# Setup by column halves, a gate moved to its own FFN, and four unused products in a two-layer trunk kernel

## The diff under test

The first shift and gain are summed in two column halves (columns 0 to 511 of both, then 512 to 1023); after the first half PE multiplies unit 0 (GA of step 0) and unit 1 (now GA of step 1, into other PSUM banks), and after the second half GB of steps 0 and 1. GpSimd (POOL) makes the low parts of units 1 and 2. Weight loads are issued ahead of the blocks. ACT issues the scratch write and all loads that followed it only after the high part of unit 3. The gate of the second FFN is no longer summed in the mixing (whose sums become 1024 wide instead of 2048, at other steps) but in the second FFN. Four products of 128x512 whose result nobody reads are added to the setup.

```diff
-MIX_ADA = ((0, 16, 12), (0, 20, 15), (0, 23, 18), (1, 25, 20), (0, 26, 21), (1, 28, 23), (0, 29, 24), (1, 31, 26))
+HALF = D // 2
+ADA_WIDTH = D // 2
+ADA_GATE = D // ADA_WIDTH
+MIX_ADA = ((0, 16, 12), (1, 17, 14), (0, 20, 16), (1, 22, 18), (0, 24, 22), (1, 26, 25), (0, 30, 27), (1, 33, 28))
...
+def lo_on_pool(u):
+    return u in (1, 2)
+def lo_count(u, on_pool):
+    return sum(1 for i in range(u + 1) if lo_on_pool(i) == on_pool)
...
-        mix_acc = region(1024, 2 * D)
-        mix_acc_cols = region(0, 3 * D)
-        mix_raw = [region(3072, 2 * D), region(5632, 2 * D)]
+        mix_acc = region(1024, D)
+        mix_acc_cols = region(0, 2 * D)
+        mix_raw = [region(3072, D), region(4096, D)]
...
+        FIRST_BANK = (7, 6)
...
         def quarter(l, s, t, q):
+            if l == 0 and s == 0:
+                return q // 2 * 4 + t * 2 + q % 2 + 1
             return ((l * NSUB + s) * TOK + t) * 4 + q + 1
...
+        def wait_lo(eng, u):
+            if lo_on_pool(u):
+                eng.wait_ge(lo_pool, lo_count(u, True))
+            else:
+                eng.wait_ge(lo_ready, lo_count(u, False))
+        def gate_bank(l, f, j, t):
+            return 2 * t if l == 0 and f == 0 and j == 1 else GU + t
...
             return l * LAYER_UNITS + k
-        def ada_width(f):
-            return ADA_COLS[f] // ADA_STEPS
-        def ada_view(f, half):
-            w = ada_width(f)
+        def ada_steps(l, f):
+            return ADA_GATE if l == DEPTH - 1 and f == 1 else ADA_STEPS
+        def ada_source(l, f, j):
+            c0 = (j - 1) * ADA_WIDTH
+            if f == 0:
+                return l, MOD + c0
+            return (l, 2 * MOD + 2 * D + c0) if c0 < D else (l + 1, c0 - D)
+        def ada_view(half):
+            w = ADA_WIDTH
             at = 2 * MOD + half * 4 * w
             return arena[:, at:at + 4 * w].rearrange("p (c n) -> p c n", n=w)
...
+        def ffn_unit(q, opening):
+            if opening and q in (1, 2):
+                return ("GA", "GB")[q - 1], 2 - q
...
-                b, k = n // KC, n % KC
-                sp.dma_start(ada_raw[:, n % 4, :],
-                             A["ada_w"][0, k * P:k * P + P, b * D:b * D + D]).then_inc(ada_full[n % 4], 16)
+                h, k = n // KC, n % KC
+                sp.dma_start(ada_raw[:, n % 4, :].rearrange("p (b x) -> p b x", b=2),
+                             A["ada_w"][0, k * P:k * P + P, 0:2 * D].rearrange("p (b x) -> p b x", b=2)[:, :, h * HALF:h * HALF + HALF])\
+                    .then_inc(ada_full[n % 4], 16)
...
                 if u >= RAW:
-                    sp.wait_ge(lo_ready, u - RAW + 1)
+                    wait_lo(sp, u - RAW)
...
+            load(0, 0)
             for n in range(4, 8):
                 first_modulation(n)
-            load(0, 0)
+            load(0, 1)
             for n in range(8, 12):
                 first_modulation(n)
-            load(0, 1)
+            load(0, 2)
             for n in range(12, 16):
                 first_modulation(n)
-            load(0, 2)
...
                 def ada_load(j, half):
-                    if f == 0 or l < DEPTH - 1:
+                    if j <= ada_steps(l, f):
                         ada_half_load(j, half)
                 def ada_half_load(j, half):
-                    w = ada_width(f)
-                    lw, col = (l, MOD) if f == 0 else ((l + 1) % DEPTH, 0)
+                    lw, col = ada_source(l, f, j)
                     sp.wait_ge(ada_sums, ada_before(l, f, j) + 4 * half - 4 + SUMS_AHEAD)
-                    sp.dma_start(ada_view(f, half),
-                                 A["ada_w"][lw, 4 * P * half:4 * P * half + 4 * P, col + (j - 1) * w:col + j * w]
+                    sp.dma_start(ada_view(half),
+                                 A["ada_w"][lw, 4 * P * half:4 * P * half + 4 * P, col:col + ADA_WIDTH]
                                  .rearrange("(c p) n -> p c n", p=P)).then_inc(ada_half[half], 16)
...
-                            sp.wait_ge(sc_done, l * NJ + (8, 24)[b])
-                        sp.dma_start(mix_raw[b], A["ada_w"][l, k * P:k * P + P, 2 * MOD + D:3 * MOD]).then_inc(mix_ada[b], 16)
+                            sp.wait_ge(sc_done, l * NJ + HEADS)
+                        sp.dma_start(mix_raw[b], A["ada_w"][l, k * P:k * P + P, 2 * MOD + D:2 * MOD + 2 * D]).then_inc(mix_ada[b], 16)
...
+            for u in (1, 2):
+                pool.wait_ge(hi_ready, u + 1)
+                pool.tensor_tensor(w_lo[:, u % RING, :], w_raw[:, u % RAW, :],
+                                   w_hi[:, u % RING, :].bitcast(F32), ALU.subtract).then_inc(lo_pool, 1)
...
                             act.wait_ge(gu_done, n + j + 1)
                         else:
                             act.wait_ge(unit_used, used(l, k0) + end)
-                        act.activation(ffn_s[:, t, :], ps[:, GU + t, 0:FB], ACT.Silu).then_inc(silu_done, 1)
+                        act.activation(ffn_s[:, t, :], ps[:, gate_bank(l, f, j, t), 0:FB], ACT.Silu).then_inc(silu_done, 1)
...
                 for j in range(FSTEPS - 1):
-                    step(j, max(3 * j, 1), lambda i: hi_parts(l, k0 + 3 * j + AHEAD + i))
+                    step(j, max(3 * j, 1 if opened else 2), lambda i: hi_parts(l, k0 + 3 * j + AHEAD + i))
...
-            act.wait_ge(setup_dve, 3)
-            act.dma_start(A["scratch"][:, :, :].rearrange("a h n -> h a n"), vec[0:8, :, 0:384]).then_inc(scratch_out, 16)
             act.wait_ge(x_in, 16)
             act.preload_act_table_set(SQRT)
             for t in range(TOK):
...
             for t in range(TOK):
                 scale_x(0, 0, t)
             hi_parts(0, 0)
+            for t in range(TOK):
+                for q in range(2):
+                    round_quarter(0, 0, t, q)
             hi_parts(0, 1)
+            hi_parts(0, 2)
+            act.wait_ge(mod_made, mods_before(0, 0))
+            for t in range(TOK):
+                for q in (2, 3):
+                    shift_quarter(0, 0, t, q)
+                    round_quarter(0, 0, t, q)
+            hi_parts(0, 3)
+            act.wait_ge(setup_dve, 3)
+            act.dma_start(A["scratch"][:, :, :].rearrange("a h n -> h a n"), vec[0:8, :, 0:384]).then_inc(scratch_out, 16)
             act.wait_ge(scratch_out, 16)
             sc = A["scratch"]
             for i in range(2):
...
             act.dma_start(cmp_01[:, :, :], A["k_cmp01"]).then_inc(const_in, 16)
             act.dma_start(sink[:, :, :].rearrange("p l h -> p (l h)"),
                           A["attn_sinks"].rearrange("l h -> (l h)").unsqueeze(0).to_broadcast([P, DEPTH * HEADS])).then_inc(const_in, 16)
-            act.wait_ge(mod_made, mods_before(0, 0))
-            high_h(0, 0, 0)
-            high_h(0, 0, 1)
-            hi_parts(0, 2)
-            hi_parts(0, 3)
...
                     def sums(pair):
                         if j < ADA_FIRST and l == 0 and f == 0:
                             gate_sum(4 * j + pair)
-                        if (j, pair) == (3, 0):
+                        if (j, pair) == (3 + 3 * f, 0):
                             dve.wait_ge(cols_ps, l * 6 + 1 + 4 * f)
-                            gate(l, 2 * f, 2 * KC)
-                        if (j, pair) == (4, 0):
+                            gate(l, 2 * f, 0 if f else 2 * KC + KC * l)
+                        if (j, pair) == (4 + 4 * f, 0):
                             gate_turned(2 * f, l * 3 + 1 + 2 * f)
-                        if 0 <= j - ADA_FIRST < ADA_STEPS and (f == 0 or l < DEPTH - 1):
+                        if 0 <= j - ADA_FIRST < ada_steps(l, f):
                             ada_sum(j - ADA_FIRST + 1, pair)
                     step(j, lambda i: lo_parts(l, k0 + 3 * j + AHEAD + i), sums)
                 def ada_sum(j, pair):
-                    w = ada_width(f)
-                    acc = ada_acc[:, (j - 1) * w:j * w]
+                    acc = ada_acc[:, (j - 1) * ADA_WIDTH:j * ADA_WIDTH]
...
             dve.memset(rel[32:33], 1.0).then_inc(setup_dve, 1)
-            dve.wait_ge(setup_pe, 2)
-            dve.tensor_copy(vec[0:8, :, 0:384], ps[0:8, 4:6, 0:384]).then_inc(setup_dve, 1)
...
-            for n in range(8):
+            def first_shift_gain(h, made):
+                cols = ps[:, FIRST_BANK[h], 256:256 + KC]
+                c0 = 4 * h
+                dve.wait_ge(setup_pe, 9 + h)
+                made.counted(dve.tensor_tensor(modc[:, 0, c0:c0 + 4], cols[:, 0:4], adab_t[:, c0:c0 + 4], ALU.add))
+                made.done(dve.tensor_tensor(modc[:, 0, KC + c0:KC + c0 + 4], cols[:, 4:8], adab_t[:, KC + c0:KC + c0 + 4], ALU.add))
+                made.done(dve.scalar_tensor_tensor(out=mod_a[:, 0, c0:c0 + 4], in0=modc[:, 0, KC + c0:KC + c0 + 4], scalar=1.0,
+                                                   in1=ln_t[:, 0, c0:c0 + 4], op0=ALU.add, op1=ALU.mult))
+            for n in range(4):
                 first_sum(n)
+            dve.wait_ge(setup_pe, 2)
```

(118 more changed lines are left out.)

## The computation

```python
def reference(x, c, ...):
    c_act = jax.nn.silu(c)
    for l in range(DEPTH):
        mod = (c_act @ ada_w[l] + ada_b[l]).reshape(bsz, N_SUB, 3, D_MODEL)
        x = sandwich(x, mod, 0, ln_pre[l], ln_post[l],
                     lambda h: swiglu(h, ffn_w_gate[l, 0], ffn_w_up[l, 0], ffn_w_down[l, 0]), FFN_RES)
        x = sandwich(x, mod, 1, ln_pre[l], ln_post[l], lambda h: token_mixing(h, ...), 1.0)
        x = sandwich(x, mod, 2, ln_pre[l], ln_post[l],
                     lambda h: swiglu(h, ffn_w_gate[l, 1], ffn_w_up[l, 1], ffn_w_down[l, 1]), FFN_RES)
    return x

def sandwich(x, mod, i, ln_pre, ln_post, fn, res_w):
    shift, scale, gate = mod[:, i, 0][:, None, :], mod[:, i, 1][:, None, :], mod[:, i, 2][:, None, :]
    h = rms_norm(x, ln_pre[i]) * (1 + scale) + shift
    return x + res_w * gate * rms_norm(fn(h), ln_post[i])
```

## Where the time went without the edit

| what | before |
|---|---|
| median of 3 runs | 1439.09 us (1438.53 to 1440.38) |
| the profiled execution: time, span | 1436.26 us, 1434.5 us |
| PE busy | 1362.8 us (95%) |
| DVE busy / ACT busy / POOL busy | 1002.8 us (70%) / 696.1 us (49%) / 1.2 us (0%) |
| chain of waits by engine | PE 66%, DVE 15%, ACT 10%, issue 5%, DMA 3% |
| PE busy in 0 to 27 us / 27 to 48 us | 4.42 us / 9.51 us |
| PE busy in 48 to 100 us | 51.30 us of 52 |
| PE busy in 240 to 520 us / 960 to 1230 us | 267.09 us / 258.41 us |
| DMA share in 0 to 27 / 27 to 48 / 48 to 100 us | 0.92 / 1.04 / 0.91 |

### Its profile

How to read it: one execution, slowest core, us unless ns; L and a number is a source line. 1 busy time by engine, 2 the same in 40 slices (tenths; PEclk the granted TensorE clock), 3 DMA queues, 4 the chain that set the end, 5 groups by cost and what they waited for, 6 DMA issues and landing times.

```text
span 1434.5 us, 18690 instructions
## 1 busy us (share of the span) xinstructions
PE 1362.8 (95%) x7413; PEld 1145.1 (80%) x7413; DVE 1002.8 (70%) x1459; ACT 696.1 (49%) x997; POOL 1.2 (0%) x9
## 2 busy tenths in 40 slices
PE   2799999999999999999999999999999999999998
PEld 2688888989777787888888888899887778788886
DVE  5777886586887757677766787666788876654543
ACT  2534435554666447343465434374455654644442
POOL 0000000000000000000000000000000000000000
PEclk9799999999999999999999999999999999999999
DMA  9998984744455553888828899647335555275550
GB/s 335 332 325 295 312 303 146 211 121 145 148 190 192 177 176 123 288 286 272 275 77 284 305 318 309 220 120 210 132 107 174 195 186 177 85 239 194 187 176 30
DMA packets 207815, 300.30 MB, mean 209 GB/s; under 512 B 11847, under 2 KB 153935, under 8 KB 205680
## 3 DMA queue, kind: packets, MB, share of 16 engines
q1 hardware_dynamic: 204760, 296.49, 62.1%
q10 hardware_dynamic: 2968, 2.62, 0.6%
HBM read 298.00 MB, written 1.07 MB: 208 GB/s over the span
## 4 chain that ended last, share of the span: by engine, by line
PE 66%; DVE 15%; ACT 10%; issue 5%; DMA 3%; SPq 2%; DVEq 0%; ACTq 0%
PE ps L1359 20%; PE ps L1361 20%; PE ps L1360 20%; DVE w_lo L862 4%; ACT w_hi L576 4%; PE ps L1372 1%; DMA arena<-in_ada_w 1%; PE ps L1434 1%; ACT arena L694 1%; DVE arena L1338 1%; DMA w_raw<-in_w_in 1%; SPq L533 1%; PE ps L1753 1%; PE ps L1399 1%; DVE x L946 1%
## 5 line engine op out<-in xcount | busy, mean ns | idle before, releaser
L862 DVE TENSOR_TENSOR w_lo<-w_raw,w_hi 128x2048 fp32r<-128x2048 f32 x204 | 466.5, 2289 | 178.7 <-ACT w_hi L576 177.5
L576 ACT ACTIVATE w_hi<-w_raw 128x2048 fp32r<-128x2048 f32 x204 | 389.5, 1910 | 195.6 <-PE ps L1361 156.7
L1359 PE MATMUL ps<-w_hi,h_hi 128*128 128x512 f32 (+2 forms) x1056 | 407.0, 385 | 6.7 <-DVE h_lo L914 6.1
L1361 PE MATMUL ps<-w_hi,h_lo 128*128 128x512 f32 (+2 forms) x1056 | 399.7, 379 | 0.0
L1360 PE MATMUL ps<-w_lo,h_hi 128*128 128x512 f32 (+2 forms) x1056 | 399.3, 378 | 0.0
L1359 PEld LDWEIGHTS ps<-w_hi,h_hi 128*128 128x128 f32 x1056 | 200.0, 189 | 44.7 <-issue 6.3
L1361 PEld LDWEIGHTS ps<-w_hi,h_lo 128*128 128x128 f32 x1056 | 199.9, 189 | 37.7
L1360 PEld LDWEIGHTS ps<-w_lo,h_hi 128*128 128x128 f32 x1056 | 200.3, 190 | 34.5
L1359 PE MATMUL ps<-w_hi,act_hi 128*128 128x512 f32 x480 | 191.6, 399 | 9.1 <-DVE arena L1118 9.1
L1360 PE MATMUL ps<-w_lo,act_hi 128*128 128x512 f32 x480 | 190.0, 396 | 0.0
L1361 PE MATMUL ps<-w_hi,act_lo 128*128 128x512 f32 x480 | 189.9, 396 | 0.0
(11 more groups left out here) (201 smaller groups left out, 1309.9 us busy)
## 6 DMA issues: line engine op xcount, KB each, us to landing
w_raw<-in_w_in SPq DMA_DIRECT2D x104, 512.0 KB, 4.7
arena<-in_ada_w SPq DMA_DIRECT2D x48, 1024.0 KB, 7.3
w_raw<-in_ffn_w_gate SPq DMA_DIRECT2D x88, 512.0 KB, 4.0
w_raw<-in_ffn_w_up SPq DMA_DIRECT2D x88, 512.0 KB, 5.1
w_raw<-in_ffn_w_down SPq DMA_DIRECT2D x88, 512.0 KB, 4.6
arena<-in_ada_w SPq DMA_DIRECT2D x24, 512.0 KB, 6.6
w_raw<-in_w_branch SPq DMA_DIRECT2D x24, 512.0 KB, 4.7
arena<-in_ada_w SPq DMA_DIRECT2D x16, 768.0 KB, 6.6
```

Of the source, the lines that this page charges most:

```text
L576: act.activation(w_hi[:, u % RING, :], w_raw[:, u % RAW, :], ACT.Copy).then_inc(hi_ready, 1)
L862: dve.tensor_tensor(w_lo[:, u % RING, :], w_raw[:, u % RAW, :], w_hi[:, u % RING, :].bitcast(F32), ALU.subtract).then_inc(lo_ready, 1)
L1359: pe.matmul(out_, lh, rh, start=first, stop=False, skip_group_check=True)
L1361: return pe.matmul(out_, ll, rh, start=False, stop=last, skip_group_check=True)
```

## A guess before measuring

PE was taken to bound the kernel nearly everywhere except in the setup and at some mixing waits. Sum: 1439.1 + 5.5 (setup) - 4.5 (mixing) + 0.5 (moved column sums), about 1440.5 us, range 1430 to 1447.

## Measured

The edit cost 0.72% of the run time.

| what | kernel before | changed kernel |
|---|---|---|
| median | 1439.74 us (1438.53 to 1441.12) | 1450.01 us (1449.04 to 1451.10) |
| ratio, 95% interval | | 1.0072 (1.0056 to 1.0088) |
| span of the profiled execution | 1434.5 us | 1447.2 us |

The change makes the kernel 10.3 us slower. The profiled executions differ by more, 12.7 us, because the one of the kernel before ran 3.5 us under its median (1436.26 us) and the one of the changed kernel 1.0 us under its own (1449.04 us).

A forecast was written before the change was run, and what follows sets the result against it.

The forecast's parts named there:

- moved column sums: Two FFNs: column sums moved there were to cost about 1 us; the forecast's sum took 0.5 us.
- PE starts at about 30 us: Setup: column halves let PE begin at about 30 us; 48 products, 11 us, fill time that was idle.
- The second half's sums still end near 43 us: Setup: eight sums of 1.29 us behind the first half's work end near 43 us; GB starts at about 48.5 us.
- ACT's issues hold up the first Silu: Setup: from about 52 us ACT waits some 2 us, then issues for 8 us; first Silu at about 63 us.
- DVE's step 0, 14 us, holds the first down product: First FFN: DVE's low parts, gate sums and smaller work put the product 14 us after the Silu, about 77 us.
- The setup costs 4 to 7 us net: Setup: first down product about 77 us against product 96 through at 71.9 us before; with some slow clock, 4 to 7 us.
- The mixing gains 4 to 5 us of the masks' wait: Mixing: half-wide modulation sums leave steps where PE waits 9.1 us for DVE's masks; 4 to 5 us of it gained.

## Review

### Why the prediction was wrong

The forecast was 1440.5 us (1430 to 1447), no change; measured were 1450.0 us. Its sum took 0.5 us for the moved column sums, where its text said 1 us; that is too small to matter here.

Two errors partly cancelled: the setup cost 18 us net instead of 4 to 7, and the mixing gained 13 us instead of 4 to 5.

The main cause of the outcome is the new setup. With the mixing and gate part alone the kernel took 1430.9 us, 7.7 us less than before; with the setup by column halves added it took 1450.0 us, 10.3 us more than before. The halves give PE 48 products early, but put the rest of the start behind one chain: second half's sums, ACT's issues, first Silu, DVE's step 0, first down product. By the traces the first FFN ended (DVE's first residual sum began) at 240.3 us before, 242.0 us with the mixing and gate part alone and 260.9 us in the changed kernel. With the new setup it ended at 258.0 us when the low parts were back on DVE, at 255.0 us when ACT issued its loads early, and at 252.4 us with both.

- **PE starts at about 30 us.** It started at 32.98 us. PE lost nothing by it, as it ran out of products at 47.9 us anyway; but DVE began the second half's sums behind the same work, and so later too.
- **The second half's sums still end near 43 us.** This is the step that failed, and the largest part of the error in the setup. The sums ended at 54.3 us: two of the eight took 5.4 instead of 1.3 us while GpSimd made its two low parts (10.65 us), which is 8.3 us; the other 3 us are that DVE began them later than reckoned, at 35.5 us. With the low parts back on DVE no sum was slowed, the sums ended at 51.2 us although DVE did 4.6 us more, and the kernel was 7.9 instead of 10.3 us behind, which taken alone is not clear of the noise. No run ended the sums near 43 us: where ACT's loads were issued early as well, they waited for their blocks. The prediction had left out what GpSimd's help costs DVE. The Trainium skill, page "SBUF — State Buffer", section "Who interferes with whom", says that a DVE instruction with two SBUF inputs contends with a GpSimd instruction that reads SBUF; by its section "Summary: rules for kernel authors" the second of the two to issue is blocked until the first finishes. The trace agrees: both instructions read two SBUF tensors, GpSimd's first one began at 37.02 us and the sum behind it at 37.77 us, and each of the two sums ran 5.4 us beside a GpSimd instruction of 5.3 us.
- **ACT's issues hold up the first Silu.** Right. Behind the high part of unit 3 ACT writes the bias scratch, waits for the write and issues the loads of the mixing's constants. From the write at 63.03 us to the last issue's end at 75.44 us it was 12.4 us, where 10 were forecast: the write landed after 4.81 us and one issue took 3.63 us. With the issues back in the hole, where ACT waits for the second half's modulation, the Silu came at 67.94 instead of 76.76 us, and the kernel was 2.9 instead of 10.3 us behind, the largest single effect found.
- **DVE's step 0, 14 us, holds the first down product.** Right: 77.18 to 90.52 us is 13.3 us. With both faults undone and the four gate sums moved to step 1 besides, the product came 5.2 us sooner, but the first FFN ended only 1.5 us sooner, as a weight load now came later, and the kernel took 1443.6 us, no less than without this move (1440.0 us).
- **The setup costs 4 to 7 us net.** This was the way from product 96 of the kernel before, reckoned to be through at 71.9 us, to a first down product at 77 us, with some slow clock. In the trace of the kernel before the first down product started at 73.17 us; in the changed kernel it started at 90.52 us, 17.4 us later. The net cost was 18 us by the medians. Of the 13.5 us by which the down product missed 77 us, 11 us are the late sums and 2.4 us ACT's issues.
- **The mixing gains 4 to 5 us of the masks' wait.** The gain was 6.8 + 6.3 = 13.1 us, mostly by another mechanism. The masks' wait did fall, from 9.1 to 3.8 us, but other waits grew and PE's idle time in the first mixing went from 12.9 to 12.2 us only, in the second from 13.0 to 11.5 us. What went is falls of the clock to half for some 3.4 us, 1.7 us each: in the first mixing there were four before and none after, in the second four before and one after. Two of the four in each mixing began within 1.2 us behind the masks' waits of 2.07 and 2.47 us; with these waits at 0.74 and 1.17 us they were gone. So the masks' wait was worth more than its idle time, as far as the traces go: no run shortened it alone. The other two falls followed no wait.
- **The moved column sums cost 1 us.** They cost 3.4 and 1.9 us in the two FFNs. The 8 products, 16 instructions that take 1.90 us, used to fill a hole at the start of the FFN (at 543.73 us in the trace of the kernel before). Now they stand in a step in which PE has no hole (at 645.40 us in that of the changed kernel), and PE's idle time in the FFN is 1.7 us longer. In the first of the two the clock also fell once more than before.

Left open: with both faults of the setup undone the kernel was still 1.4 us behind the kernel before, and so 9.1 us behind the mixing and gate part alone. By its trace the second half's modulation was made at 59 us, where the old setup made the whole modulation at 46 us, and DVE's step 0 still followed; no run isolates that remainder. And why the clock fell in the old mixings and not in the new ones isn't shown, only that it went with the sums' new width and places: it fell neither in the changed kernel's first mixing nor in either mixing of the run with the old setup, and at most once in each mixing of the other runs, all of which had the new sums, against four times in each before.

### What to carry to other kernels

Before work is moved to an idle engine, look at what its neighbour does in that time: here an idle GpSimd cost VectorE 8.3 us for 4.6 us of work taken off it. Work started early is a gain only up to the next thing that everything waits for; follow the chain to the first point at which the old order had slack, and price each instruction stream in order, DMA issues included. And when a stretch gets faster, compare its idle time and its busy time: here busy time fell by 6.1 us with the same products, and that was the clock. As far as these traces go, a wait of 2 us can cost its own length and a fall of the clock, 1.7 us, besides.

### What the runs showed of the hardware

- A 128x1024 multiply-add of DVE took 1.28 us alone and 5.4 us beside a GpSimd subtraction of 128x2048 that took 5.3 us (DVE does that in 2.29 us).
- In each mixing of the kernel before, in which PE was busy 96% of the time, TensorE's clock fell four times from 2.4 to 1.2 GHz for some 3.4 us. Two of these falls came right behind waits of 2.07 and 2.47 us, two behind 20 us without a wait (one in a slice with no idle time at all, 524 to 533 us). Each fall cost 1.7 us, and their number decides differences of this size.
- Eight DMA issues of ACT took 8.0 us before, 7.6 us after and 7.4 us (36.76 to 44.14 us) with the issues early; single ones of the changed kernel took from 0.4 to 3.63 us. A write of 24 KB to DRAM had landed 4.81 us after its issue began.
